# Order of turns and value products in the attention stage of a hybrid decoder layer

### What does this kernel compute?

```python
s = jnp.einsum('bgrqd,bgqkd->bgrqk', qi, ksel) * scale      # selected
p_s = masked_softmax(s, smask[:, :, None])
o_s = jnp.einsum('bgrqk,bgqkd->bgrqd', p_s.astype(dt), vsel)
...
s = jnp.einsum('bgrqd,bgkd->bgrqk', qi, kwi) * scale        # window of 512
p_w = masked_softmax(s, wmask)
o_w = jnp.einsum('bgrqk,bgkd->bgrqd', p_w.astype(dt), vwi)
...
o = (gates[..., 0:1] * unblock(o_c) + gates[..., 1:2] * unblock(o_s)
     + gates[..., 2:3] * unblock(o_w))
```

### What does the change do?

The list of a unit's steps is no longer made of pairs of products kept together. After turn j comes the product of tile j - 2, one at a time, and the single steps are spread evenly over the unit's eight slots. The last three products follow one another as before. The steps themselves, the buffers and the other engines' work are the same.

```diff
-        PVS, PV_LAG = 2, 2
-
         def plan_attention():
...
             for v in range(NV):
                 base = per * (v + 1) + 1
+                tail = []
+                if v % 2 == 0:
+                    tail.append(("turn_ret", v // 2))
                 n = len(key_tiles(v))
-                tail = [[("turn_ret", v // 2)]] if v % 2 == 0 else []
-                done = 0
-                for j in range(n):
-                    tail.append([("turn_p", v, j)])
-                    if j + 1 >= done + PVS + PV_LAG:
-                        tail.append([("output", v, k) for k in range(done, done + PVS)])
-                        done += PVS
-                if done < n:
-                    tail.append([("output", v, k) for k in range(done, n)])
-                total, at = sum(len(unit) for unit in tail), 0
-                for unit in tail:
-                    slots[base + per * at // total].extend(unit)
-                    at += len(unit)
+                for j in range(n + 2):
+                    if j < n:
+                        tail.append(("turn_p", v, j))
+                    if j >= 2:
+                        tail.append(("output", v, j - 2))
+                for x, st in enumerate(tail):
+                    slots[base + per * x // len(tail)].append(st)
                 slots[base + per - 1].append(("close", v))
```

### What does the profiler show before the change?

One profiled execution on the slowest core, in us unless ns is written; L12 is line 12 of the kernel. 1 busy time (PEld: TensorE's weight loads), 2 busy tenths in 40 slices (PEclk: granted clock), 3 DMA queues, 4 the chain that ended last, 5 costly groups with the idle time before them and its releaser, 6 DMA issues.

```text
span 1637.8 us, 22286 instructions
## 1 busy us (share of the span) xinstructions
PE 1595.9 (97%) x8486; PEld 1307.1 (80%) x8486; DVE 940.4 (57%) x1615; ACT 594.6 (36%) x1030; POOL 79.2 (5%) x126
## 2 busy tenths in 40 slices
PE   8999999999899999999999999999999999999997
PEld 6888888889666666688888888888888888888885
DVE  7834556563777776543456565656565655566342
ACT  6115343345677767632322122212221222133221
POOL 0111221121000000000000000000000000000000
PEclk9999999999899999999999999999999999999998
DMA  6423232236000000320221112111211121122000
GB/s 224 141 97 116 84 122 97 83 98 211 27 18 14 18 10 2 137 108 0 78 77 39 38 38 77 38 38 38 77 38 38 40 75 38 38 78 103 26 39 39
DMA packets 53242, 110.61 MB, mean 68 GB/s; under 512 B 13104, under 2 KB 22320, under 8 KB 53168
## 3 DMA queue, kind: packets, MB, share of 16 engines
q1 hardware_dynamic: 45744, 85.47, 15.9%
q0 software_dynamic: 7424, 24.12, 4.4%
HBM read 89.65 MB, written 19.92 MB: 67 GB/s over the span
## 4 chain that ended last, share of the span: by engine, by line
PE 93%; DVE 3%; issue 2%; ACT 1%; DMA 0%; DVEq 0%; POOLq 0%; POOL 0%; SPq 0%; ACTq 0%
PE ps L1574 28%; PE ps L1190 15%; PE ps L1192 15%; PE ps L1191 15%; PE ps L1305 5%; PE ps L1479 5%; PE ps L1434 3%; PE ps L1440 2%; PE ps L1561 1%; PE ps L1195 1%; PE ps L1358 1%; PE ps L1442 1%; PE ps L1259 0%; PE ps L1274 0%; PE ps L1258 0%
## 5 line engine op out<-in xcount | busy, mean ns | idle before, releaser
L2138 DVE TENSOR_TENSOR h<-h,ps 128x512 f32<-128x512 f32 x336 | 224.3, 686 | 137.8 <-PE ps L1192 136.2
L1574 PE MATMUL ps<-htl,wuh 128*128 128x512 f32 x672 | 206.9, 389 | 0.0
L1574 PE MATMUL ps<-hth,wuh 128*128 128x512 f32 x672 | 206.9, 389 | 0.0
L1574 PE MATMUL ps<-hth,wul 128*128 128x512 f32 x672 | 206.9, 389 | 0.0
L1190 PE MATMUL ps<-wh,xth 128*128 128x512 f32 (+1 forms) x448 | 184.7, 412 | 7.7 <-DVE wl L1708 7.7
L1192 PE MATMUL ps<-wh,xtl 128*128 128x512 f32 (+1 forms) x448 | 169.8, 379 | 0.0
L1191 PE MATMUL ps<-wl,xth 128*128 128x512 f32 (+1 forms) x448 | 168.9, 377 | 0.0
L1134 ACT ACTIVATE ffh<-ffa 128x1024 fp32r<-128x1024 f32 x22 | 23.3, 1061 | 358.3 <-DVE ffa L2165 358.3
L1574 PEld LDWEIGHTS ps<-htl,wuh 128*128 128x128 f32 x672 | 126.1, 188 | 26.2
L1574 PEld LDWEIGHTS ps<-hth,wul 128*128 128x128 f32 x672 | 126.1, 188 | 26.2
L1574 PEld LDWEIGHTS ps<-hth,wuh 128*128 128x128 f32 x672 | 126.1, 188 | 26.2
(11 more groups left out here) (261 smaller groups left out, 2913.4 us busy)
## 6 DMA issues: line engine op xcount, KB each, us to landing
wuraw<-in_w_up SPq DMA_DIRECT2D x44, 512.0 KB, 5.1
wraw<-in_w_in SPq DMA_DIRECT2D x48, 256.0 KB, 3.3
proj_d<-stage POOLq DMA_DIRECT2D x48, 256.0 KB, 2.3
wdraw<-in_w_down SPq DMA_DIRECT2D x22, 512.0 KB, 3.6
rin<-proj_d POOLq DMA_DIRECT2D x32, 256.0 KB, 4.6
xraw<-in_xt SPq DMA_DIRECT2D x16, 256.0 KB, 6.1
owraw<-in_w_out SPq DMA_DIRECT2D x8, 512.0 KB, 5.8
h<-in_x SPq DMA_DIRECT2D x1, 4096.0 KB, 16.5
```

What stands on the lines that cost most here:

```text
L1574: mm = nc.tensor.matmul(ps[:, 2 * part + half, :], w_, x_[:, k, half * 512:(half + 1) * 512], start=(k == 0 and i == 0), stop=(k == NK - 1 ...
L2138: nc.vector.tensor_tensor(hh, hh, ps[:, 4 + o_ % 4, :], ALU.add).then_inc(dn_add, 1)
```

### What were the times without the change?

| quantity | value |
|---|---|
| median of 3 runs | 1639.8 us (1639.57 to 1642.68) |
| the profiled execution | 1639.57 us, span 1637.8 us |
| TensorE busy | 1595.9 us, 97% of the span |
| VectorE busy | 940.4 us, 57% |
| ScalarE busy | 594.6 us, 36% |
| chain that ended last | PE 93%, DVE 3%, issue 2%, ACT 1% |

### What did the forecast say?

TensorE was taken to bound the attention stretch and the time after it. Switches of 16 us less 4 us hidden by waiting gave 1639.8 + 12 = 1652 us, range 1643 to 1659.

### What happened to the run time?

The kernel now needs 0.54% more time.

The kernel after takes 1650.3 us (median of 5 runs, 1650.11 to 1651.16), the kernel before measured beside it 1642.7 us (1639.57 to 1643.05). The ratio is 1.0054, 95% interval 1.004 to 1.0069: slower by half a percent, clear of the noise. Single executions of the kernel before lie between 1639.5 and 1643.5 us, and beside the experiments its median was 1640.0 to 1640.4, so the difference in time is about 9 to 10 us. The profiled executions agree: the span goes from 1637.8 to 1648.4 us. TensorE's busy time goes from 1595.9 to 1611.4 us with the same 8486 matmul records.

What follows compares the result with a forecast made beforehand.

Steps and rivals of the forecast that it cites:

- TensorE bounds the attention: Attention, about 408 to 700 us: TensorE is the limit, busy 275 of 292 us, VectorE and ScalarE 204 each.
- the delay reaches the end: After the attention stretch TensorE is the limit again, so the 12 us of delay there lengthen the whole kernel.
- The price and number of switches: Attention on TensorE: about 130 groups of products instead of about 68, 62 more at 0.26 us, 16 us.
- What is given back: Attention: TensorE's 17 us idle hide part; short first units wait for softmax, a slower TensorE waits less; 4 us off.
- The sum: Whole kernel: 1639.8 + 12 = 1652 us; slower given 0.80.
- The strongest way to the other side: TensorE's weight loads wait 11.3 us behind ScalarE's copies; if switches overlap loads and half goes, 1634 us; faster given 0.10.

### Why the time rose, and what the prediction had right and wrong

The main cause of the slower time, 1650.3 us where the kernel before takes 1640 to 1643, is the change of array shape. A value product loads 64 columns of weights (128 rows by 64, 128\*64), the turns and score products around it 128\*128. A group is a run of products with no turn or score between them. Each group pays about 0.11 us going in (four turns and then a product 0.54 us, four turns in a group 0.43) and about 0.16 us more before the instruction behind it starts (a single product 0.59 us, a further product in a group 0.43). The change made 130 groups out of 66. In the last four token tiles, 40 groups more cost 11.1 us, 0.28 us each. With every step left in its slot of the kernel after, and only the products of a slot put behind its turns, there are 98 groups, and the kernel took 1641.5 us instead of 1650.3, 0.26 to 0.28 us for each group fewer. And with products widened to 128 columns, so that the shape stays (but for the compressed tile's product), the last four token tiles took 194.8 us with pairs and 194.8 with singles.

The trace shows where the price arises. Where the shape stays, the next weight load starts 0.002 us after the start of the matmul ahead of it and runs beside it. At a change it starts 0.20 us after the last turn's matmul on the way in, and 0.31 us after the product's last matmul on the way out. In the widened kernels these gaps are gone, except at the compressed tile's product, whose weights have 63 rows: there the load still starts 0.31 us after the matmul ahead of it. The number of columns alone is not what counts: the turn of the compressed tile has 63 columns (128\*63), and its loads follow those of the other turns 0.002 us after a matmul's start.

The Trainium skill says of this in TensorEngine Tiling (Array Packing), Key Properties: "Changing tiling mode (not just tile) drains the TensorE". These runs agree with it: the 0.20 and 0.31 us stand where the shape changes between 128\*128 and 128\*64, and 0.002 us where it stays.

Point by point:

- That TensorE bounds the attention and that the delay reaches the end: right. Its idle time in that stretch is 17 of 292 us before and 12 of 302 after, and the span grew by 10.6 us, the attention alone by 10.0.
- The price and number of switches, 62 times 0.26 us, 16 us: right in kind and nearly in size. The plans hold 64 more groups (66 before, where 68 were counted), and the price came out at 0.26 to 0.28 us, so 17 to 18 us.
- What is given back, 4 us, because short first units wait and a slower TensorE waits less: too small, and the reason was incomplete. In the first four token tiles 24 more groups, worth 6.2 us or more, come with 1.1 us less time, so about 7 us came back there. Half of it is no mere hiding: the first two tiles became 3.7 us shorter than before. With singles in these two tiles alone the kernel took 1636.8 us beside 1640.2 for before. From 428 to 466 us, with the clock full in both, TensorE was idle there for 3.8 us instead of 6.8, and the score products waited 1.7 us instead of 4.7 for ScalarE's exponentials. The likely way, read from the order and not tested by itself: before, all three products of a unit with three key tiles stood in one slot, so the next scores, and the softmax steps that wait for them, came late. A smaller part is the clock, which the prediction had put at nothing: its mean from 408 to 450 us, where it rises from 1.2 to 2.4 GHz, was 0.88 of full with singles and 0.84 before, which is at most 1.7 us by an estimate from these rows. Whether the order brings the higher clock was not tested apart.
- The sum, 12 us more: it came out at 10.6 us by the spans and about 9 us by the ratio of 1.0054. The two terms missed in opposite directions, the switches by 1 to 2 us too few and what is given back by about 3 us too little, so part of the closeness of the sum is luck.
- The strongest way to the other side, that weight loads wait less behind ScalarE's copies: the wait named fell, from 11.3 to 3.2 us, and bought nothing. It was mostly the switch under another name. A weight load behind a product starts late because the shape changes; where a copy happened to end last in that time, the profile puts the wait down to the copy, else to "issue", that is to nothing that it shows. The sum of these rows went from 49.7 us at 66 groups over 60.2 at 98 to 70.4 at 130, while the copy's row alone went from 11.3 over 17.9 to 3.2. The trace of before bears this out: from 430 us on, 24 first loads behind a 128\*64 product are put down to the copy and 26 to "issue", and all 50 start 0.31 us after the start of the product's last matmul. That even spacing can save time was right all the same, but in the first tiles, where the scores' wait for the exponentials fell, and not by the copies.

What stays open is how the time given back divides between order and clock, and how the order of the first units shortens the scores' wait.

### What carries over to other kernels?

Where TensorE is the limit, count the changes of weight shape in its order, not only its matmuls: the start-to-start time of a group of one against a group of two gives the price before anything is built, and a weight load that does not start beside the matmul ahead of it shows which changes count. In this kernel it paid to keep matmuls of one shape together where TensorE hardly waits, and to spread them where it does; the order that is best for the short units at the start need not be the one for the long units behind them. A wait that the profile puts down to another engine is only a gain to be had if the total of waits at that place falls with it.

### What did the runs show of the hardware beyond that?

A product of 64 columns is not only smaller than one of 128. A product is four matmul records, two for each of its two halves (two heads each), and each record streams 256 columns in both cases. With 64 columns of weights they start in pairs, one of each half, 7 ns apart and each pair 0.216 us after the last; with 128 columns they start singly, 0.215 us apart. So a further product took 0.43 us against 0.86. The Trainium skill has in TensorEngine Tiling (Array Packing), Key Properties, that different tiles can load weights and multiply in parallel. The starts agree with that: the two narrow halves lie in different columns of the array and start side by side. The weight loads are not what makes the wide product slow: they took 190 ns there against 137 ns for the narrow ones, but the turns, whose loads are 128\*128 too, start a matmul every 0.109 us, at half as many columns.
